# Two chained transformer blocks: the merge's end and the first MLP tiles in token halves, and new written orders for three stages

### What is the reference?

```python
def second_block(x, ...):
    h = _modulate(_rms(x, norm_attn), mod_x[0], mod_x[1])
    qkv, z, beta_lg, decay_lg, cq, ckv, k_rope, gates = _split_in(h @ w_in)
    ...                                              # delta rule -> o_gdn, latent attention -> o_mla
    x = x + mod_x[2] * _merge(_gdn_out(o_gdn, z, gdn_out_norm), o_mla, gates, w_branch_gdn, w_branch_mla, w_out)
    x = x + mod_x[5] * _sq_relu_mlp(_modulate(_rms(x, norm_mlp), mod_x[3], mod_x[4]), w_mlp_in, w_mlp_out)
    return x

def _merge(o_gdn, o_mla, gate_logits, w_branch_gdn, w_branch_mla, w_out):
    g_gdn, g_mla = jnp.split(gate_logits, 2, axis=-1)
    y = sigmoid(g_gdn) * (o_gdn @ w_branch_gdn) + sigmoid(g_mla) * (o_mla @ w_branch_mla)
    return y @ w_out

def _sq_relu_mlp(h, w1, w2):
    return square(relu(h @ w1)) @ w2
```

### What was edited?

- The last two of the eight output tiles of the merge are computed in two halves of 256 tokens each, in the order tile 6 first half, tile 7 first half, tile 6 second half, (sum of squares of the first half), tile 7 second half. Squares, the sum over channels, the root and the norm are done for each token half by itself, with three matmuls with ones in each half.
- The first four MLP tiles are computed from weights in another layout (w_m1: two blocks of channels for all four tiles in one chunk), block by block and in token halves: eight PSUM banks hold four tiles in two halves each. The other tiles go as before, over eight banks in place of four.
- The norm is one VectorE instruction (x times gain times root) in place of two; ScalarE makes the high part with the shift as its bias, VectorE the low part with the shift in the same instruction.
- ScalarE loads the table for the root ahead of the output tiles. Branch outputs y1 and y2 are split ahead of the first gate's sigmoid on ScalarE, and ahead of the weight chunks of the gates and branches on VectorE.
- The middle, delta-rule and latent stages have new strings of order on every engine; the steps themselves stay.

A line of "..." stands for what is left out: names of semaphores, and all but the first line of each order for TensorE (the strings of the other engines change in the same way).

```diff
--- before.py
+++ after.py
...
@@ -144,6 +146,12 @@
         if acc is None:
             return self.e.activation(o, i, f, bias=bias, scale=scale)
         return self.e.activation(o, i, f, bias=bias, scale=scale, accum_out=acc)
+    def tables(self, f):
+        if self.e is not None and self.set != SETS[f]:
+            self.set = SETS[f]
+            self.e.preload_act_table_set(self.set)
     def copy(self, o, i):
         return QUIET if self.e is None else self.e.tensor_copy(o, i)
@@ -331,7 +339,9 @@
             columns("w_bm", [mt])
         columns("w_out2", range(8))
         for k0 in (0, 16):
-            columns("w_mlp1", range(k0, k0 + 16))
+            if k0 == 0:
+                rows("w_m1", 0)
+            columns("w_mlp1", range(k0 or 4, k0 + 16))
             columns("w_mlp2", range(8), 16, k0)
         first_merge = last_two + 1
@@ -896,51 +906,51 @@
         mixed = [("a_ct", 3), ("w_used", CI["w_rg", 3][0]), ("a_y", 3), ("rk_rot", 7), ("rg_ev", 3), ("a_rs", 3), ("a_gn", 3)]
         TURNS0 = {
-            "PE": ("ssssssssmmissssisssssiiiVVVVtVVVVtVVVVttVVVVVtoooooooooooooooooKKeKKqqqqqqqeqKKxxxx"
...
+            "PE": ("ssssssssimsssisssssiiVVVVVtVVtVVVVVtVtVVVooooooooosmoooooooKKeKKqqqqqqqeqKKxxxxKCqvvqvvKvxxvqxivxqvK"
...
         }
         TURNS = {
-            "PE": ("pppppppgsssgsgsbBbBpppppppppsssssppssbbBBppppppppssbBsbBpppppppppsbBpBppppppppssBbBbsbBsbBsBbBbBpBps"
...
+            "PE": ("ppgsssgpsppgppspbBBpsbssppspppppspssBbpppsbBppspbpBppsbBppppppppspbBspBsBpbBbpsBpbspbpBsBbBpbBppppsB"
...
         }
         def walk_streams(table, engine, streams):
@@ -2324,14 +2334,14 @@
             load_to(e, got, CI["w_kr", 0][0])
         TURNS2 = {
-            "PE": ("kkkkkkkkkkkkkkkkkkzkkzkkkzzffzffzqquutfftffzzqquunqtffvvttvffvvvtvvtvvvvvtvvzvvzvqquuntfftffzzqquutf"
...
+            "PE": ("kkkkkkkkkkkkkkkkkkzkkzkkzzffzffzqquutfftfzfzquqntutvqvfftvtvvvftvfvtvvvvzvzqvuvvuvqvfftqzfztftqvuutn"
...
         }
         def gdn_pe(e):
@@ -2886,9 +2896,6 @@
         def branches_of(mt):
             return [(("w_bg", mt), y1H, y1, "y1"), (("w_bm", mt), y2H, y2, "y2")]
-        def added(k):
-            return ("x_mid", k)
         def merge_sp(e, got):
             fence(e, latent_end)
             for mt in range(8):
@@ -2929,18 +2936,52 @@
                     b = take()
                     whole(project(e, CI[key], KT, [(b, NT, *cols_of(hi, lo, NT), lambda k, ev=ev: [(ev + "_lo", k)])]))
                     free[b], BK["br", mt, g] = [("br", mt, g)], b
-            for mt in range(8):
+            for mt in range(6):
                 b = mt % 4
                 whole(project(e, CI["w_out2", mt], KT, [(b, NT, *cols_of(mH, mL, NT), lambda k: [("m_lo", k)])]))
-                free[b] = [("x_mid", mt)]
-            fence(e, free[5])
-            sum_of_two(e, "pl", 5)
-            free[5], BK["pl"] = [("pl_ln",)], 5
+                free[b] = [("x_mid", mt, 1)]
+            out_half(e, 0, 6)
+            out_half(e, 0, 7)
+            out_half(e, 1, 6)
+            sum_half(e, 0, 2)
+            out_half(e, 1, 7)
+        def out_half(e, t, mt):
+            c, b = CI["w_out2", mt][0], 4 + 2 * t + mt - 6
+            w = chunks[c]
+            e.wait_ge(*at("w_lo", c))
+            fence(e, free[b])
+            for k in range(KT):
+                o, r = k * 128, k * NT + t * NC
+                e.wait_ge(*at("m_lo", k))
+                m = three(e, P(b * 512, NC), R(w["hi"] + o, 128), R(w["raw"] + o, 128), R(mH + r, NC), R(mL + r, NC), k == 0,
+                          k == KT - 1)
+            if t:
+                m.then_inc(*up("w_used", c))
+            else:
+                m.then_inc(*up("o2_half", mt))
+            free[b] = [("x_mid", mt, t)]
+        def sum_half(e, t, b):
+            fence(e, [("pl_zadd", 5)] + free[b])
+            e.matmul(P(b * 512, NC), ONES, S(SQ["pl"][1] + t * NC, NC), True, False).then_inc(*up("pl_zsum", t, 0))
+            e.wait_ge(*at("pl_zsq", 6, t))
+            e.matmul(P(b * 512, NC), ONES, S(GA[0] + t * NC, NC), False, False).then_inc(*up("pl_zsum", t, 1))
+            e.wait_ge(*at("pl_zsq", 7, t))
+            e.matmul(P(b * 512, NC), ONES, S(GA[1] + t * NC, NC), False, True).then_inc(*up("pl_zsum", t, 2))
+            free[b], BK["pl", t] = [("pl_ln", t)], b
         def merge_act(e, got):
             fence(e, latent_end)
             for mt in range(8):
                 for g in range(2):
+                    if mt == 0:
+                        ev, hi, lo = (("y1", y1H, y1), ("y2", y2H, y2))[g]
+                        for k in range(KT):
+                            e.act(R(hi + k * NT, NT), S(lo + k * NT, NT), ACT.Copy).then_inc(*up(ev + "_hi", k))
                     if 8 * g + mt in EARLY:
                         o = S(GA[(2 * mt + g) % 6], NT)
                         e.wait_ge(*at(f"back{g}", mt))
@@ -2952,38 +2993,57 @@
                         e.wait_ge(*at("m_s", mt - 3))
                     e.act(S(GA[(2 * mt + g) % 6], NT), P(BK["gate", mt, g] * 512, NT), ACT.Sigmoid).then_inc(*up("gate", mt, g))
                     if mt == 0:
-                        ev, hi, lo = (("y1", y1H, y1), ("y2", y2H, y2))[g]
-                        for k in range(KT):
-                            e.act(R(hi + k * NT, NT), S(lo + k * NT, NT), ACT.Copy).then_inc(*up(ev + "_hi", k))
+                        hi_to(e, got, CI[branches_of(0)[g][0]][0])
                 for g, (key, _, _, _) in enumerate(branches_of(mt)):
                     hi_to(e, got, CI[key][0] + 1)
                 e.wait_ge(*at("m_s", mt))
                 e.act(R(mH + mt * NT, NT), S(mL + mt * NT, NT), ACT.Copy).then_inc(*up("m_hi", mt))
-            for mt in range(8):
+            e.tables(ACT.Ln)
+            for mt in range(7):
                 hi_to(e, got, CI["w_out2", mt][0] + 1)
                 if mt:
                     pl_square(e, mt - 1)
-            pl_square(e, 7)
+            for t, mt in ((0, 6), (0, 7), (1, 6)):
+                last_square(e, t, mt)
+            hi_to(e, got, M1[0])
+            pl_root(e, 0)
         def pl_square(e, k):
-            e.wait_ge(*at("x_mid", k))
+            e.wait_ge(*at("x_mid", k, 1))
             if k >= 2:
                 e.wait_ge(*at("pl_zadd", k - 1))
             e.act(S(SQ["pl"][k % 2], NT), S(XT + k * NT, NT), ACT.Square).then_inc(*up("pl_zsq", k))
+        def last_square(e, t, mt):
+            e.wait_ge(*at("x_mid", mt, t))
+            e.act(S(GA[mt - 6] + t * NC, NC), S(XT + mt * NT + t * NC, NC), ACT.Square).then_inc(*up("pl_zsq", mt, t))
+        def pl_root(e, t):
+            row = S(R5 + t * NC, NC)
+            e.wait_ge(*at("pl_zsum", t, 2))
+            e.act(row, P(BK["pl", t] * 512, NC), ACT.Ln, scale=1.0 / 1024, bias=S(EPS6, 1)).then_inc(*up("pl_ln", t))
+            e.wait_ge(*at("pl_ln", t))
+            e.act(row, row, ACT.Exp, scale=-0.5).then_inc(*up("pl_rs", t))
+        def pl_pool(e):
+            for i in range(1, 6):
+                e.wait_ge(*at("pl_zsq", i))
+                if i > 1:
+                    e.wait_ge(*at("pl_zadd", i - 1))
+                e.tt(S(SQ["pl"][i % 2], NT), S(SQ["pl"][i % 2], NT), S(SQ["pl"][1 - i % 2], NT), AD).then_inc(*up("pl_zadd", i))
         def merge_dve(e, got):
             fence(e, latent_end)
+            for g, (key, hi, lo, ev) in enumerate(branches_of(0)):
+                lo_to(e, got, CI["w_gate", 8 * g][0])
+                for k in range(KT):
+                    e.wait_ge(*at(ev + "_hi", k))
+                    e.tt(R(lo + k * NT, NT), S(lo + k * NT, NT), R(hi + k * NT, NT).bitcast(F32), SU).then_inc(*up(ev + "_lo", k))
+                lo_to(e, got, CI[key][0])
             for mt in range(8):
                 for g in range(2):
-                    if 8 * g + mt in EARLY:
-                        continue
-                    lo_to(e, got, CI["w_gate", 8 * g + mt][0] + 1)
-                    if mt == 0:
-                        ev, hi, lo = (("y1", y1H, y1), ("y2", y2H, y2))[g]
-                        for k in range(KT):
-                            e.wait_ge(*at(ev + "_hi", k))
-                            e.tt(R(lo + k * NT, NT), S(lo + k * NT, NT), R(hi + k * NT, NT).bitcast(F32),
-                                 SU).then_inc(*up(ev + "_lo", k))
+                    if mt and 8 * g + mt not in EARLY:
+                        lo_to(e, got, CI["w_gate", 8 * g + mt][0] + 1)
                 for g, (key, _, _, _) in enumerate(branches_of(mt)):
                     lo_to(e, got, CI[key][0] + 1)
                     e.wait_ge(*at("w_used", CI[key][0]))
@@ -2994,20 +3054,31 @@
                 e.tt(S(mL + mt * NT, NT), S(GA[2 * mt % 6], NT), S(GA[(2 * mt + 1) % 6], NT), AD).then_inc(*up("m_s", mt))
                 e.wait_ge(*at("m_hi", mt))
                 e.tt(R(mL + mt * NT, NT), S(mL + mt * NT, NT), R(mH + mt * NT, NT).bitcast(F32), SU).then_inc(*up("m_lo", mt))
-            for mt in range(8):
+            for mt in range(6):
```

(201 more changed lines are left out.)

50 lines of the change are left out of this document (16 added, 34 removed).

### Where does the old version spend its time?

The page is one execution under the profiler, slowest core; times in us unless marked ns, Lnnn a source line. Parts: engine busy times, 40 slices in busy tenths (PEclk is TensorE's granted clock), DMA queues, the critical chain, the costliest instruction groups (busy, mean ns, idle before and its releaser), DMA issues.

```text
span 2413.8 us, 29380 instructions
## 1 busy us (share of the span) xinstructions
PE 2326.1 (96%) x11790; PEld 1877.0 (78%) x11790; DVE 1300.0 (54%) x1995; ACT 953.2 (39%) x1656; POOL 352.4 (15%) x344
## 2 busy tenths in 40 slices
PE   8999999989999998999999999999999999999999
PEld 6777777768778876899998898776666787788887
DVE  4553755367666336667666766424455533542442
ACT  3234444442222235444454544354544423331331
POOL 1001033031001110133222333111111001000000
PEclk9999999999999999999999999999999999899999
DMA  5211232235565121111000001111001334233332
GB/s 196 78 54 64 85 105 70 88 121 193 178 203 169 58 89 61 57 45 36 27 27 19 18 32 49 36 54 35 27 20 54 122 101 131 70 97 97 99 100 79
DMA packets 60181, 195.69 MB, mean 81 GB/s; under 512 B 6672, under 2 KB 11536, under 8 KB 59664
## 3 DMA queue, kind: packets, MB, share of 16 engines
q1 hardware_dynamic: 60048, 193.83, 24.3%
HBM read 187.25 MB, written 6.55 MB: 80 GB/s over the span
## 4 chain that ended last, share of the span: by engine, by line
PE 89%; DVE 7%; ACT 2%; issue 1%; POOL 1%; DMA 0%; SPq 0%; DVEq 0%; ACTq 0%
PE ps L133 85%; PE ps L136 4%; DVE sb L166 2%; DVE sb L158 2%; DVE r L158 2%; ACT sb L145 1%; ACT r L145 1%; DVE r L166 1%; ACT L143 0%; POOL sb L158 0%; DVE sb L163 0%; POOL sb L149 0%; DMA sb<-in_w_aq 0%; POOL sb L163 0%; SPq L187 0%
## 5 line engine op out<-in xcount | busy, mean ns | idle before, releaser
L133 PE MATMUL ps<-r 128*128 128x512 f32 (+1 forms) x7032 | 1599.7, 386 | 52.6 <-DVE r L158 26.6
L133 PEld LDWEIGHTS ps<-r 128*128 128x128 f32 x7032 | 1277.3, 189 | 330.1 <-issue 40.1
L133 PE MATMUL ps<-sb 128*128 128x128 f32 (+5 forms) x3756 | 691.3, 332 | 30.6 <-DVE sb L158 9.6
L158 DVE TENSOR_TENSOR r<-sb,r 128x1024 fp32r<-128x1024 f32 (+3 forms) x405 | 425.3, 1060 | 428.7 <-ACT r L145 427.9
L133 PEld LDWEIGHTS ps<-sb 128*128 128x128 f32 (+1 forms) x3756 | 506.6, 192 | 173.4 <-issue 115.9
L145 ACT ACTIVATE r<-sb 128x1024 fp32r<-128x1024 f32 (+3 forms) x437 | 377.9, 886 | 595.4 <-PE ps L133 461.9
L158 POOL TENSOR_TENSOR sb<-sb 128x512 f32<-128x512 f32 (+3 forms) x228 | 275.1, 1213 | 1513.6 <-ACT sb L145 1000.5
L145 ACT ACTIVATE sb<-ps 128x512 f32<-128x512 f32 (+3 forms) x498 | 216.2, 454 | 457.5 <-PE ps L133 278.5
L158 DVE TENSOR_TENSOR sb<-ps,sb 128x512 f32<-128x512 f32 (+3 forms) x286 | 170.3, 605 | 204.5 <-PE ps L133 194.2
L166 DVE SCALAR_TENSOR_TENSOR sb<-sb 128x512 f32<-128x512 f32 (+5 forms) x224 | 236.8, 1067 | 26.9 <-ACT sb L145 24.9
L145 ACT ACTIVATE sb<-sb 128x512 f32<-128x512 f32 (+5 forms) x304 | 156.4, 529 | 80.0 <-POOL sb L158 33.1
(11 more groups left out here) (24 smaller groups left out, 196.3 us busy)
## 6 DMA issues: line engine op xcount, KB each, us to landing
sb<-in_w_mlp SPq DMA_DIRECT2D x64, 512.0 KB, 3.5
sb<-in_w_mod SPq DMA_DIRECT2D x48, 512.0 KB, 4.4
sb<-in_w_qkv SPq DMA_DIRECT2D x24, 512.0 KB, 3.6
sb<-in_w_g SPq DMA_DIRECT2D x20, 512.0 KB, 3.9
sb<-in_w_u SPq DMA_DIRECT2D x20, 512.0 KB, 4.3
sb<-in_w_out SPq DMA_DIRECT2D x16, 512.0 KB, 3.5
sb<-in_w_down SPq DMA_DIRECT2D x16, 512.0 KB, 3.6
sb<-in_w_gate SPq DMA_DIRECT2D x16, 512.0 KB, 3.8
```

Of the source, the lines that this page charges most:

```text
L133: return QUIET if self.e is None else self.e.matmul(o, l, r, start=start, stop=stop)
L158: return QUIET if self.e is None else self.e.tensor_tensor(o, a, b, op)
```

### How long did it take before?

| engine | busy us | share of the span | instructions |
|---|---|---|---|
| TensorE, matmul (PE) | 2326.1 | 96% | 11790 |
| TensorE, weight load (PEld, beside PE) | 1877.0 | 78% | 11790 |
| VectorE (DVE) | 1300.0 | 54% | 1995 |
| ScalarE (ACT) | 953.2 | 39% | 1656 |
| GpSimd (POOL) | 352.4 | 15% | 344 |

### What happened to the run time?

The edit saved 0.92% of the run time.

The kernel after takes 2391.89 us (median of 4 runs, 2391.3 to 2392.37), the kernel before 2414.31 us beside it: ratio 0.9908, 95% interval 0.9890 to 0.9925, so 22.4 us faster. The forecast was 2401 us, 13 us faster, in a range of 2388 to 2412 us. The profiled execution's span went from 2413.8 to 2390.3 us.

A forecast was written before the change was run, and what follows sets the result against it. The prediction took TensorE, busy for 96% of the span, as the bound. From 2414 us it took 5 us for the merge's end, 3 us for its start and 5 us for the new orders: 2401 us, between 2388 and 2412 us.

The forecast's parts named there:

- Merge's end: Between the channel sums and second MLP tile, 13.8 us lost, 2 to 3 us left, 6.1 us paid: 5 us net gain.
- the term of 5.0 us for 144 pairs of half matmuls: Last two output tiles (48 pairs) and first four MLP tiles (96 pairs): 0.035 us more per pair of halves.
- What covers the norm: At the merge's end, matmuls of another token half beside squares, root and norm leave 2 to 3 us of 13.8 us lost.
- Merge's start: TensorE's 3.3 us wait for the delta branch's split should go, as ScalarE splits ahead of the gate: 3 us gain.
- The written orders: New orders bear on 31.2 us idle in the middle stage and 28.8 us in the delta rule's: 5 us gain, wide spread.
- Delta rule and latent stage: Delta rule's 28.8 us of idle time shared the orders' 5 us gain; latent stage, 0.7 us left, could hardly gain.
- The forecast's rival: New orders make engines wait for each other in middle and delta-rule stages, 30 us: 2436 us, 2421 at half; slower 0.11.

### Why was the prediction right in its direction and too small?

**The main cause.** The kernel became 22.4 us faster because TensorE, which is busy for 96% of the span, lost waits in the merge and in the middle stage, and in the middle stage also time at the lower clock that came with them. With the new merge (its start and its end) and MLP start alone, under the old orders, it was 12.5 us faster (2401.79 us); with the middle stage's new order alone 10.0 us (2404.25 us); with the new orders of the delta rule and the latent stage alone it took the time of before (2413.8 us, ratio 0.9990 to 1.0007). The first two add up to the whole. The forecast had 13 us; that the time still lies in its range is due to the wide spread it put on the orders, and not to its sum.

**Merge's end: mechanism right, price too high.** The forecast took 13.8 us as lost between the sums over the channels and the second MLP tile, expected 2.5 us to be left, and paid 6.1 us for half matmuls and more sums: 5 us. What was left is 0.64 + 0.54 + 1.14 + 0.63 = 2.95 us, close to the forecast. The step that failed is the term of 5.0 us for 144 pairs of half matmuls at 0.035 us. It took the mean of a group (88.3 us / 648 = 0.136 us) for the price of a matmul of 256 columns; the 288 new ones added 0.122 us each. With 144 further pairs in the kernel after, the stretch from the first gate tile to the first sum grew by 2.0 us, 0.014 us a pair, and the whole kernel by 1.4 us. So the sum is 13.8 - 2.95 - 2.0 - 0.8 (two sums of 1.46 us in place of 1.02 + 1.12 us) = 8.1 us, and with the wait at the merge's start 11 us; from the first gate tile to the end the traces differ by 11.4 us. The kernel before has only short runs of these matmuls, of 12 or 24, and each run's last one is counted to its end, 0.28 us behind its start, where the next one would start after 0.12 us: in the latent stage 72 cost 9.1 us, 0.126 us each. In the memory attention 144 cost 20.6 us, 0.143 us each; some of its runs of 12 are longer than that explains (1.59 to 2.00 us), for a reason that stays open. The Trainium skill ("TensorE: Matmul & The Clock Gate", section "Wait — 56ns, not 53.3ns?") states that back-to-back matmuls at the full clock start N / 2.4 GHz plus about 2.5 ns apart, which by estimate makes a pair of halves 2.5 ns dearer than a whole one. The trace has 14 ns, more than that estimate, and the measurement decides; it is far below the 35 ns of the forecast.

**What covers the norm.** The forecast said that each step of squares, root and norm has matmuls of another token half beside it. The halves alone don't do that: with them kept, but the first four MLP tiles computed one by one, the kernel took 2400.09 us, 8.2 us more than with the four summed block by block. TensorE then waited 5.32 us for the norm's first blocks, and 1.25 and 2.08 us within the first tile. VectorE needs about 1.8 us for one block's two halves and TensorE 0.7 us of matmuls for it with one tile at a time; with four tiles it has 2.9 us. A part of the 8.2 us is the lower clock behind these waits: it was 0.66 from 2050 to 2055 us, where TensorE ran on without a further wait.

**Merge's start: right.** The forecast took the 3.3 us that TensorE waited for the split of the delta branch's output as won. After the change the gate and branch tiles run through that place without a wait; the first one, of 0.37 us, comes 132 us later, ahead of the output tiles.

**The written orders: half of what they gave.** The forecast put 5 us on them, since 31.2 us of idle time in the middle stage and 28.8 us in the delta rule's were open. All of the gain is the middle stage's, 11.3 us between equal points of the two traces, and 10.0 us timed alone. The step that failed is the size. It was a guess, as the forecast said, and it counted idle time alone: of the 11.3 us, 6.3 us were idle time and 5.0 us busy time with the same matmuls. The clock accounts for the busy time: in windows of 10 us around its drops in this stage it was 0.66, 0.83, 0.83, 0.66 and 0.83 before, and 0.83 and 0.66 after. By estimate from these numbers that is 23.8 us at half speed before and 10.2 us after, and 13.6 us less at half speed are worth up to 6.8 us of matmuls. One letter of VectorE's order shows how that comes: a weight split stood ahead of four evictions and waited 3.90 us for a copy that ScalarE made behind a table load of 1.28 us; TensorE waited 3.77 us, and its clock was 0.51 of full speed in the 7 us around its going on. With that letter alone moved, the same work took 4.3 us less, 1.4 us of idle time and 2.9 us of busy time, and the kernel 3.2 us less (2411.09 us; interval 1.2 to 5.6 us). The Trainium skill ("PSUM — Partial Sum Buffer", section "Engine vs sequencer instructions") states that the queues of ScalarE, VectorE and GpSimd are strictly first in, first out; the trace agrees, since the evictions, whose scores TensorE had ended at 243.1 us, started only at 246.06 us, when the split ended. How the rest of the middle order's gain, some 7 us, spreads over its other letters was not measured one by one.

**Delta rule and latent stage.** The forecast rightly put nothing on the latent stage. In the delta rule's stage 28.8 us were open, and the new order won nothing: its stage is 0.3 us shorter, as the wait ahead of its first products with 128 weight columns grew from 3.3 to 6.5 us and the rest behind it went from 627.0 to 623.3 us. That wait is the delta order's own; with the middle order alone it stayed at 3.31 us, with the delta rule's and the latent order alone it was 6.51 us.

**The way it could have ended slower.** The forecast's rival, new orders that make engines wait for each other, shows in that one wait and nowhere as a loss in the whole.

### What carries over to other kernels?

Price a smaller shape from a long run of it, start to start, and not from a group's mean: the mean of short runs counts each run's end, and here it made the half matmuls' extra cost 2.5 times too large. Where an engine is the bottleneck, a wait in front of it is worth its length and, if the granted clock falls in it, what the clock takes behind it; read the clock in a window of a few microseconds after the wait. Where another engine sets the pace behind the wait, as VectorE did at the old norm with a block every 1.78 us, the lower clock adds little. When a norm stands between two chained products, sum several output tiles block by block, so that every normed block has more matmuls than it cost to make; halves of the tokens alone did not cover it here (8.2 us slower).

### What did the runs show of the hardware?

TensorE's clock fell at waits, which a stage's mean hides: the middle stage's mean was 0.98, but in the 7 us that hold the last 0.9 us of a wait of 3.77 us and the matmuls behind it it was 0.51, that is 1.2 GHz of 2.4 GHz for nearly all of it, and in the 21.95 us around the old norm the granted clock was 0.69. Not every wait of that length did it: the merge's first 174 us, which hold the wait of 3.30 us, show 1.00, and the 11.2 us of matmuls ahead of that wait ran without a gap. In the new merge's end, with waits of at most 1.14 us, the clock stayed at 1.00:

```profile
2028.07:2060.37 32.30, 29.35 (x230) 28.16 (x228) 20.55 (x40) 16.42 (x34) 0.00 (x0) 1.00 0.27 82
```
